# Reordered passage from mixer to feed-forward part, and up products of 512 columns with edge columns kept by VectorE

## Chip, cores and metric

One Trainium2 chip, 8 NeuronCores, each with its own batch element and no traffic between the cores. The metric is the device time in microseconds (us) of the slowest core. PE is TensorE, DVE VectorE, ACT ScalarE, POOL GpSimd, SP SyncE, whose queue issues nearly all DMAs of the part that matters here.

## What is computed

One layer of a hybrid encoder on x of 4096 rows by 1024, per core (reference, cut):

```python
x1 = x  + rmsnorm(merged @ w_out) * g_post_mix        # merged: gated sum of retention and SGU, from h = rmsnorm(x)
h2  = rmsnorm(x1, g_pre_ffn)
hid = h2 @ w_up                                        # 1024 -> 5632 channels
hid = conv1d(hid, conv_w, kernel 3, padding 1) + conv_b # depthwise along the rows
a, b = split(hid)
y  = x1 + rmsnorm((gelu(a) * b) @ w_down) * g_post_ffn  # 2816 -> 1024
```

## The kernel before, in words

The order of work is written out by hand, engine by engine (`sync_prog`, `tensor_prog`, `scalar_prog`, `vector_prog`, `gpsimd_prog`), with semaphores between them. Three stages follow each other.

1. A backward sweep over 32 chunks of 128 rows (keys, values, SGU values, backward retention states).
2. The mixer, 8 tiles of 512 rows (`for j in range(NST + 1)`). A tile does the Q and U products, the output projection WO of the tile before it, then gates G, AR and AS (`t` 0 to 23) with retention and spatial products between them, then 8 pairs SO and RO (`b` 0 to 7). Which of the 8 PSUM banks a product takes is planned by `place`: each kind of product goes round a list of banks, and waits for the last reader of the bank it gets. G, AR and AS share `BULK` (0, 1, 2, 3); scores S, state updates F, spatial products SP and transposes YT share `SMALL` (4, 5); SO and RO use `BIG`.
3. The feed-forward part. Its unit is a step K: one block of 128 of the 5632 channels for one tile of 512 rows. 44 steps make a tile, there are 8 tiles, and 11 steps (`PER`) make a period P. In a step PE does `up` (L732 to L748), ACT the first tap of the convolution plus bias (L1117) and, in every second step, the gelu (L1121), DVE the two other taps (L1378), POOL the product of the two halves (L1581). From period 4 on, PE also does 4 products of `down` per step for the tile before. In each period one chunk of x1 is read, normalised (`square2`, `normed2` on ACT, `front` on POOL), transposed on PE (`front`, L728) and written on DVE to the tile buffer HB by `hb_write` (L1136). At the end of a chunk of output DVE (L1387) and POOL (L1590) apply norm and residual, and SP stores it.

An up tile needs one row on each side of its 512 for the convolution, so HB holds 514 columns, and the product is made in two halves of 258 columns, two PSUM banks (a pair) for one step:

```python
for t in range(2):
    for kb in range(8):
        ins = e.matmul(up_pair(K)[:, t * 512:t * 512 + 258], lhsT=WUP[ch // 4]...,
                       rhs=HB[j % 2][:, kb, t * 256:t * 256 + 258], start=(kb == 0), stop=(kb == 7))
```

In tile 1 (K under 44) the steps go round three pairs and wait for DVE's step K - 3; later they have two pairs and wait for K - 2, since banks 4 to 7 belong to `down`. `halos` (L1144, L1147) copies the outer columns between the two HB buffers.

At the passage from stage 2 to 3, the last mixer tile also does the fronts of chunks 0 to 4 (after pairs b = 3 to 7). Then come all 8 WO products, and behind them the up steps. SP loads the up weights from `preload`, and after the last x1 rows are stored, one up block, a row of weights, one more up block, the whole down weight WDN in two DMAs of 2.8 MB (L670), and only then the x1 chunks of the feed-forward part (`load_x1`, L569) except chunk 5.

Of the kernel before, what the change touches and what calls it, by code (L numbers as in the profile page):

```python
# [49 lines left out]
def build_nc():  # L50
# [46 lines left out]
    with ExitStack() as cm:  # L97
# [77 lines left out]
        with ExitStack() as p2:  # L175
# [29 lines left out]
            WDN = sb2("WDN", [128, NJ, D], BF16)  # L205
            HB = [HB0, HB1]
# [52 lines left out]
            d_gp, d_z, d_zst = sem("d_gp"), sem("d_z"), sems("d_zst", 2)  # L259
# [4 lines left out]
            f_act, f_xa, f_fs, f_ds = sem("f_act"), sem("f_xa"), sem("f_fs"), sem("f_ds")  # L264
# [76 lines left out]
            ALL, BIG, BULK, SMALL = tuple(range(8)), (0, 1, 2, 3, 6, 7), (0, 1, 2, 3), (4, 5)  # L341
# [32 lines left out]
            for j in range(NST + 1):  # L374
# [5 lines left out]
                if j > 0:  # L380
                    for c in range(CPS):
                        for n in range(2):
                            place(('WO', j - 1, c, n), BIG if j < NST else (6, 7, 4, 5, 2, 3), v_x1,
                                  8 * (j - 1) + 2 * c + n + 1)
# [4 lines left out]
                for t in range(-1, 24):  # L389
                    if 0 <= t < 8:  # L390
                        place(('G', j, t), BULK, v_g, 8 * j + t + 1)
                    elif 8 <= t < 16:
                        place(('AR', j, t - 8), BULK, a_tr, 8 * j + t - 8 + 1)
                    elif t >= 16:
                        place(('AS', j, t - 16), BULK, a_ts, 8 * j + t - 16 + 1)
                    c = (t + 1) // 5
                    i = 4 * j + c
                    if (t + 1) % 5 == 0 and c < CPS:
                        place(('S', i), SMALL, v_PT, i + 1)
                        if i < KV0:  # L400
                            place(('F', i, 0), SMALL, v_R, kv_val(KV0 + i, 0))
                    c = t // 5
                    i = 4 * j + c
                    if t % 5 == 0 and c < CPS and i < KV0:
                        place(('F', i, 1), SMALL, v_R, kv_val(KV0 + i, 1))
# [45 lines left out]
            def sync_prog(e):  # L451
# [122 lines left out]
                def preload():  # L574
# [21 lines left out]
                    load_xr(NST - 1, 3)  # L596

# [68 lines left out]
                e.dma_start(out=gpostffn[:], in_=rows[1:2, :].to_broadcast([128, D])).then_inc(d_gp, 16)  # L666
                e.wait_ge(p_wo, 8 * NST)
                load_up(10)
                for g in range(2):
                    e.dma_start(out=WDN[:, g * 11:(g + 1) * 11, :].rearrange("p j c -> p (j c)"),  # L670
# [978 lines left out]
```

## Time and profile before

| | us |
|---|---|
| median of 3 runs (lowest, highest) | 2276.05 (2273.83, 2515.53) |
| profiled execution: span of its slowest core (core 5) | 2272.4 |
| spans of the 8 cores in it | 2253.9 to 2272.4 |
| PE busy, PE weight loads busy | 2191.2, 1319.1 |
| DVE busy | 1342.1 |
| ACT busy | 985.1 |
| POOL busy | 938.2 |

The profile gives no time of its own for the profiled execution apart from the span of the slowest core. Busy times are unions of an engine's instructions. Matmuls overlap in the pipeline, so that the length shown for one of them is more than the distance to the next; distances between starts are what counts. [idle <- X] ahead of an instruction says how long its engine had nothing to do, and who ended that.

### The profile page before, as it was taken

The numbers are of one execution on the slowest core, as the hardware profiler recorded it, in microseconds if no ns is written. First come the engines' busy times: TensorE is split into PE (matmuls) and PEld (weight loads), VectorE is DVE, ScalarE is ACT, GpSimd is POOL, SyncE is SP. The second block draws the span as 40 slices with busy tenths as digits, with TensorE's granted clock in tenths as the row PEclk, the third lists the DMA queues.
The fourth block names the chain that finished last, engine by engine and source line by source line (L and its number), as shares of the span: only waits on it lengthen the run. The fifth ranks groups of instructions, "written<-read, shape, count | busy, mean of one in ns | idle before, by whom it ended". The sixth has DMA issues, their size and how long they took to land.

```text
span 2272.4 us, 41088 instructions; the slowest of 8 cores (2253.9 to 2272.4 us)
## 1 busy us (share of the span) xinstructions
PE 2191.2 (96%) x14069; PEld 1319.1 (58%) x14069; DVE 1342.1 (59%) x2219; ACT 985.1 (43%) x1689; POOL 938.2 (41%) x1641
## 2 busy tenths in 40 slices
PE   2999999999999999999999979999999999999998
PEld 1544444545454545454545467777777777777774
DVE  1675667465555555565646467666666666666662
ACT  2795553323242424141414346544545445554442
POOL 2444445243434343434343334444444444444443
PEclk8999999999999999999999999999999999999999
DMA  9999997989998989888665950011111111111112
GB/s 190 226 208 219 239 178 173 212 299 205 293 219 271 216 265 222 267 218 266 205 232 165 341 205 29 29 57 57 56 57 57 56 57 57 57 57 38 39 37 76
DMA packets 112584, 360.77 MB, mean 159 GB/s; under 512 B 9856, under 2 KB 43776, under 8 KB 91776
## 3 DMA queue, kind: packets, MB, share of 16 engines
q1 hardware_dynamic: 78144, 319.83, 44.1%
q0 software_dynamic: 34240, 38.31, 13.4%
q8 instruction: 121, 1.98, 0.4%
q14 instruction: 79, 0.65, 0.1%
HBM read 325.89 MB, written 100.40 MB: 188 GB/s over the span
## 4 chain that ended last, share of the span: by engine, by line
PE 85%; DMA 6%; DVE 4%; issue 2%; POOL 2%; ACT 1%; SPq 0%; DVEq 0%; POOLq 0%; ACTq 0%
PE pb L696 29%; PE pb L745 24%; PE pb L689 14%; PE pb L763 13%; DMA z_scr<-kT 3%; DMA T<-w_in 2%; DMA xb<-x_scr 1%; PE pb L703 1%; DVE acc L1378 1%; PE pb L710 1%; DVE st L1312 1%; PE pb L728 1%; DVE R L1206 0%; PE pb L869 0%; DVE yr L1335 0%
## 5 line engine op out<-in xcount | busy, mean ns | idle before, releaser
L1378 DVE SCALAR_TENSOR_TENSOR acc<-pb,cw,acc 128x512 f32<-128x512 f32 x704 | 525.2, 750 | 325.2 <-ACT acc L1117 286.9
L745 PE MATMUL pb<-HB,WUP 128*128 128x258 bf16 x5632 | 673.5, 273 | 15.2 <-DVE acc L1378 14.4
L745 PEld LDWEIGHTS pb<-HB,WUP 128*128 128x128 bf16 x5632 | 546.6, 97 | 157.8 <-issue 23.0
L696 PE MATMUL pb<-hT,wbuf 128*128 128x512 bf16 x2304 | 529.5, 379 | 0.0
L1581 POOL TENSOR_TENSOR actT<-acc 128x128 bf16<-128x128 f32 x704 | 298.7, 456 | 496.7 <-DVE acc L1378 480.1
L1117 ACT ACTIVATE acc<-pb,cb,cw 128x512 f32<-128x512 f32 x352 | 274.0, 779 | 408.8 <-PE pb L745 408.8
L763 PE MATMUL pb<-WDN,actT 128*128 128x512 bf16 x1408 | 354.3, 379 | 0.0
L696 PEld LDWEIGHTS pb<-hT,wbuf 128*128 128x128 bf16 x2304 | 218.9, 98 | 232.9 <-issue 1.0
L763 PEld LDWEIGHTS pb<-WDN,actT 128*128 128x128 bf16 x1408 | 136.5, 98 | 100.5
L1548 POOL TENSOR_TENSOR sg<-tmp 128x512 bf16<-128x512 f32 x64 | 80.9, 1264 | 210.3 <-DVE tmp L1346 210.3
L1206 DVE SCALAR_TENSOR_TENSOR R<-R,dc,pb 128x256 f32<-128x256 f32 x240 | 100.5, 476 | 50.2 <-PE pb L710 49.8
L1029 ACT ACTIVATE kT<-pb 128x512 bf16<-128x512 bf16 x32 | 19.1, 598 | 236.6 <-PE pb L703 236.6
L696 PE MATMUL pb<-yr,wbuf 128*128 128x512 bf16 x512 | 121.0, 379 | 0.0
L696 PE MATMUL pb<-T,wbuf 128*128 128x512 bf16 x512 | 120.9, 379 | 0.0
L689 PE MATMUL pb<-wbuf,sg 128*128 128x512 bf16 x512 | 113.5, 383 | 2.0 <-POOL sg L1548 2.0
L689 PE MATMUL pb<-T,yr 128*128 128x512 bf16 x384 | 91.0, 395 | 24.8 <-DMA T<-w_in 21.1
L1121 ACT ACTIVATE acc<-acc 128x512 f32<-128x512 f32 x176 | 109.4, 621 | 11.2 <-DVE acc L1378 11.2
L1527 POOL TENSOR_SCALAR smr<-mv 128x4 f32<-128x4 f32 x32 | 6.1, 191 | 241.0 <-DVE mv L1318 241.0
L1344 DVE SCALAR_TENSOR_TENSOR tmp<-T,pb 128x512 f32<-128x512 bf16 x64 | 44.0, 688 | 90.5 <-PE pb L696 85.9
L689 PE MATMUL pb<-T,hT 128*128 128x512 bf16 x384 | 87.0, 384 | 4.6 <-DVE tmp L1234 4.6
L689 PEld LDWEIGHTS pb<-wbuf,sg 128*128 128x128 bf16 x512 | 50.5, 99 | 63.5 <-issue 4.3
L696 PEld LDWEIGHTS pb<-yr,wbuf 128*128 128x128 bf16 x512 | 50.1, 98 | 60.4
(153 smaller groups left out, 2623.8 us busy)
## 6 DMA issues: line engine op xcount, KB each, us to landing
wbuf<-wblk SPq DMA_DIRECT2D x117, 1024.0 KB, 9.9
xb<-x_scr SPq DMA_DIRECT2D x62, 512.0 KB, 4.1
out<-xb SPq DMA_DIRECT2D x32, 512.0 KB, 2.7
sg<-x SPq DMA_DIRECT2D x22, 512.0 KB, 13.0
wup_b<-w_up POOLq DMA_DIRECT2D x11, 1024.0 KB, 24.3
WUP<-wup_b SPq DMA_DIRECT2D x11, 1024.0 KB, 14.2
xr<-x SPq DMA_DIRECT2D x16, 512.0 KB, 8.4
yr<-x SPq DMA_DIRECT2D x16, 512.0 KB, 13.1
```

What stands on the lines that cost most here:

```text
L689: ins = e.matmul(bank(*key), lhsT=lhs[:, kb, c * 128:(c + 1) * 128], rhs=w[:, kb, :], start=(kb == 0), stop=(kb == 7))
L696: ins = e.matmul(bank(*key), lhsT=w[:, kb, (b % 4) * 128:(b % 4) * 128 + 128], rhs=rhs[:, kb, :], start=(kb == 0), stop=(kb == 7))
L703: ins = e.transpose(bankt(*key)[:, kb * 128:(kb + 1) * 128], src[:, kb * 128:(kb + 1) * 128], identb[:])
L745: ins = e.matmul(up_pair(K)[:, t * 512:t * 512 + 258], lhsT=WUP[ch // 4][:, kb, (ch % 4) * 128:(ch % 4) * 128 + 128], rhs=HB[j % 2][:, kb, ...
L763: ins = e.matmul(banks[4 + 2 * (P % 2) + n], lhsT=actT[:, q, :], rhs=WDN[:, jj, n * 512:(n + 1) * 512], start=(jj == 0), stop=(jj == NJ - 1))
L1117: act(out=acc[2 * (p % 2) + half][:], in_=up_pair(K)[:].rearrange("p (t n) -> p t n", t=2)[:, :, 0:256], func=AF.Identity, bias=cb[:, ch:c ...
L1121: act(out=a[:], in_=a[:], func=AF.Gelu_apprx_tanh)._wait_ge(f_cv, 2 * K).then_inc(f_ga, 1)
L1206: stt(out=R32[:, h, :], in0=R32[:, h, :], scalar=dc[:, d0 + h:d0 + h + 1], in1=src, op0=ALU.mult, op1=ALU.add).then_inc(v_R, 1)
L1344: stt(out=tmp[2 * (b % 2)][:], in0=ts_[:, b, :], scalar=1.0, in1=bank('SO', j, b), op0=ALU.add, op1=ALU.mult)._wait_ge(p_so, n + 1).then_i ...
L1378: stt(out=a[:], in0=u[:, :, tap:tap + 256], scalar=cw[:, ch, tap:tap + 1], in1=a[:], op0=ALU.mult, op1=ALU.add).then_inc(f_cv, 1)
L1548: tt(out=mT[:, b, :], in0=tmp[2 * (b % 2)][:], in1=tmp[2 * (b % 2) + 1][:], op=ALU.add)._wait_ge(v_m2, n + 1).then_inc(g_m, 1)
L1581: ins = tt(out=actT[:, slot[j, i, c4][0], :], in0=acc[2 * (p % 2)][:, c4 // 2, r], in1=acc[2 * (p % 2) + 1][:, c4 // 2, r], op=ALU.mult)
```

## The change

Four things, all in the code printed above.

- **Up products.** From tile 2 on a step makes one product of 512 columns (HB columns 2 to 513) in a single bank; four banks go round, and a step waits for DVE's step K - 4. The product is then one row late against the output, so the last two columns of each block are kept in a new tile `edge` by a DVE copy (also in tile 1), and DVE adds the two left columns in instructions of their own. `halos` loses its copy from the other HB.
- **Passage.** Fronts of chunks 0 to 4 move one pair earlier; up steps 0 and 1 go ahead of WO, steps 2 and 3 behind its first two chunks, with ACT's and DVE's parts of them placed to match; the step that follows starts at s = 4. WO uses banks 4 to 7. x1 chunks 5 to 7 are loaded in `preload`; WDN goes in four DMAs, two of them behind a later x1 load.
- **Mixer banks.** AR and AS go round three banks (0, 1, 2), and from t = 8 on the small products have three (4, 5, 3).
- **End.** The last `down` makes its left 512 columns first and then the right; ACT squares each half when it is there, DVE instead of POOL adds the right half, and the two halves are stored apart.

```diff
+            edge = ring2("edge", 2, [128, 2 * NJ, 2])
...
             def up_pair(K):
-                return pairs[K % 3 if K < STEPS else K % 2]
+                return pairs[K % 2 if K < 4 else (0, 2, 1)[(K - 4) % 3]]
+
+            def up_bank(K):
+                return banks[(K + 2) % 4]
 
             def up_free(K):
-                if K < STEPS:
-                    return K - 3
-                return K - 2
+                if K < 4:
+                    return K - 2
+                if STEPS <= K < STEPS + 4:
+                    return STEPS - 2 + (K - STEPS) // 2
+                return {4: 2, 5: -1, 6: 3}.get(K, K - 3 if K < STEPS else K - 4)
...
-            ALL, BIG, BULK, SMALL = tuple(range(8)), (0, 1, 2, 3, 6, 7), (0, 1, 2, 3), (4, 5)
+            ALL, BIG, SMALL = tuple(range(8)), (0, 1, 2, 3, 6, 7), (4, 5)
+            GBANKS, ABANKS, SMALL3 = (0, 1, 2, 3), (0, 1, 2), (4, 5, 3)
...
-                        place(('AS', j, t - 16), BULK, a_ts, 8 * j + t - 16 + 1)
+                        place(('AS', j, t - 16), ABANKS, a_ts, 8 * j + t - 16 + 1)
+                    few = SMALL if t < 8 else SMALL3
...
-                    for g in (1, 8, 3, 9):
+                    for g in range(FRONT0, FRONT0 + 3):
+                        load_x1('f', g)
+                    for g in (1, 8, 3):
                         load_up(g)
-                    load_x1('f', FRONT0)
...
+                load_dn(0)
+                load_dn(1)
                 for P in range(NPER):
...
+                    if P == 2:
+                        load_dn(2)
+                        load_dn(3)
...
-                    for t in range(2):
+                    for t in range(2 if j == 0 else 1):
                         for kb in range(8):
+                            ins = e.matmul(up_pair(K)[:, t * 512:t * 512 + 258] if j == 0 else up_bank(K),
...
+                                           rhs=HB[j % 2][:, kb, t * 256:t * 256 + 258] if j == 0 else HB[j % 2][:, kb, 2:514],
...
+                    if j == NST:
+                        e.wait_ge(f_halo, 2)
+                        e.wait_ge(f_hb, FRONT0)
+                        up(0, 0)
+                        up(0, 1)
...
+                            if j == NST and c < 2:
+                                up(0, c + 2)
...
-                        g = b - 3
-                        if j == NST - 1 and g >= 0:
+                        g = b - 2
+                        if j == NST - 1 and 0 <= g < FRONT0:
...
+                def conv(K):
...
+                    if j == 0:
+                        u = up_pair(K)[:].rearrange("p (t n) -> p t n", t=2)
+                        stt(out=a[:], in0=u[:, :, 1:257], scalar=cw[:, ch, 1:2], in1=a[:], op0=ALU.mult,
+                            op1=ALU.add).then_inc(f_cv, 1)
+                        e.tensor_copy(out=edge[1][:, ch, :], in_=up_pair(K)[:, 768:770])
+                        stt(out=a[:], in0=u[:, :, 2:258], scalar=cw[:, ch, 2:3], in1=a[:], op0=ALU.mult,
+                            op1=ALU.add)._wait_ge(f_cv, 2 * K + 1).then_inc(f_cv, 1)
+                        return
+                    a = a[:].rearrange("p t n -> p (t n)")
+                    u = up_bank(K)
+                    was = edge[j % 2]
+                    stt(out=a[:, 0:1], in0=was[:, ch, 1:2], scalar=cw[:, ch, 1:2], in1=a[:, 0:1], op0=ALU.mult, op1=ALU.add)
+                    stt(out=a[:, 1:512], in0=u[:, 0:511], scalar=cw[:, ch, 1:2], in1=a[:, 1:512], op0=ALU.mult,
+                        op1=ALU.add).then_inc(f_cv, 1)
+                    if j + 1 < NT:
+                        e.tensor_copy(out=edge[(j + 1) % 2][:, ch, :], in_=u[:, 510:512])
+                    stt(out=a[:, 2:512], in0=u[:, 0:510], scalar=cw[:, ch, 0:1], in1=a[:, 2:512], op0=ALU.mult,
+                        op1=ALU.add)._wait_ge(f_cv, 2 * K + 1)
+                    stt(out=a[:, 0:2], in0=was[:, ch, :], scalar=cw[:, ch, 0:1], in1=a[:, 0:2], op0=ALU.mult,
+                        op1=ALU.add).then_inc(f_cv, 1)
...
+                            if d == NC2 - 1:
+                                e.wait_ge(*xready('y', d))
+                                t = xbuf('y', d)[:, 512:1024]
+                                tt(out=t, in0=t, in1=yt[1][:, :], op=ALU.add)._wait_ge(f_y, 2 * d + 2).then_inc(f_xl, 1)
```

PE, from the last SO/RO pairs of the mixer into the feed-forward part, before (L696 with T and yr are SO and RO, L689 is WO, L745 an up product, L728 the transposes of a front, 16 up products a step):

```order
L696 MATMUL pb<-T,wbuf 128x512 x8
L696 MATMUL pb<-yr,wbuf 128x512 x8
L728 MATMUL pb<-identb,q_xn 128x128 x8
L689 MATMUL pb<-wbuf,sg 128x512 x64
L745 MATMUL pb<-HB,WUP 128x258 x160
L728 MATMUL pb<-identb,q_xn 128x128 x8
L745 MATMUL pb<-HB,WUP 128x258 x112
```

And now, the same place (L722, L754, L715 and L772 are these four in the changed file):

```order
L754 MATMUL pb<-identb,q_xn 128x128 x8
L722 MATMUL pb<-T,wbuf 128x512 x8
L722 MATMUL pb<-yr,wbuf 128x512 x8
L772 MATMUL pb<-HB,WUP 128x258 x32
L715 MATMUL pb<-wbuf,sg 128x512 x16
L772 MATMUL pb<-HB,WUP 128x258 x16
L715 MATMUL pb<-wbuf,sg 128x512 x16
L772 MATMUL pb<-HB,WUP 128x258 x16
L715 MATMUL pb<-wbuf,sg 128x512 x32
L772 MATMUL pb<-HB,WUP 128x258 x96
```

The last front went ahead of the last pair, and four steps moved in front of and between the WO chunks.

SP's queue, from the last weights of WO to the first x1 chunks of the feed-forward part, before:

```order
L530 DMA wbuf<-wblk 128x4096 x2
L572 DMA WUP<-wup_b 128x4096 x4
L569 DMA xb<-x_scr 128x1024
L572 DMA WUP<-wup_b 128x4096 x2
L553 DMA yr<-x 128x1024 x2
L558 DMA x_scr<-xr 128x1024 x2
L558 DMA x_scr<-yr 128x1024 x2
L572 DMA WUP<-wup_b 128x4096
L666 DMA gpostffn<-rows 128x1024
L572 DMA WUP<-wup_b 128x4096
L670 DMA WDN<-wdn_b 128x11264 x2
L569 DMA xb<-x_scr 128x1024 x7
```

And now:

```order
L538 DMA wbuf<-wblk 128x4096 x2
L577 DMA xb<-x_scr 128x1024 x3
L580 DMA WUP<-wup_b 128x4096 x5
L561 DMA yr<-x 128x1024 x2
L580 DMA WUP<-wup_b 128x4096
...
L681 DMA WDN<-wdn_b 128x5120
L681 DMA WDN<-wdn_b 128x6144
L577 DMA xb<-x_scr 128x1024
L681 DMA WDN<-wdn_b 128x5120
L681 DMA WDN<-wdn_b 128x6144
L577 DMA xb<-x_scr 128x1024 x4
```

Three x1 chunks now go ahead of the up weights, and half of WDN behind the next one.

DVE, in the last period of a feed-forward tile (from tile 2 on), behind `hb_write` of the chunk that goes to `stash` (L1378 are the two taps of a step, 8 of them four steps), before:

```order
L1136 TENSOR_TENSOR stash<-pb,gcol 128x1024
L1144 COPY HB<-HB 128x8
L1147 COPY HB<-stash 128x8
L1378 SCALAR_TENSOR_TENSOR acc<-pb,cw,acc 128x512 x8
L1365 COPY HB<-stash 128x8x128
```

And now, with the first of those four steps in full:

```order
L1203 TENSOR_TENSOR stash<-pb,gcol 128x1024
L1211 COPY HB<-stash 128x8
L1352 SCALAR_TENSOR_TENSOR acc<-edge,cw,acc 128x1
L1353 SCALAR_TENSOR_TENSOR acc<-pb,cw,acc 128x511
L1356 COPY edge<-pb 128x2
L1357 SCALAR_TENSOR_TENSOR acc<-pb,cw,acc 128x510
L1359 SCALAR_TENSOR_TENSOR acc<-edge,cw,acc 128x2
```

Two instructions a step became five, three of them with one or two columns, and the copy L1144 is gone.

## Rows read from the trace of the kernel before

**Rows 1.** Windows: length, busy (count) of PE, PEld, DVE, ACT, POOL, PEclk, DMA share, GB/s

```profile
600.00:1250.00 650.00, 647.27 (x3575) 325.05 (x3574) 367.56 (x683) 219.03 (x438) 250.85 (x330) 1.00 0.81 235
1500.00:1600.00 100.00, 99.86 (x779) 74.06 (x778) 64.60 (x89) 49.95 (x79) 46.67 (x99) 1.00 0.14 52
```

**Rows 2.** Timeline of PE, one period and a bit: start, length, count [idle before]

```profile
1426.53 1.92 PE L745 MATMUL pb<-HB,WUP 128*128 128x258 bf16 x16
...
1447.51 1.92 PE L745 MATMUL pb<-HB,WUP 128*128 128x258 bf16 x16
...
1449.72 1.03 PE L763 MATMUL pb<-WDN,actT 128*128 128x512 bf16 x4
1450.82 1.92 PE L745 MATMUL pb<-HB,WUP 128*128 128x258 bf16 x16
```

**Rows 3.** Timeline of PE at the end of the gates in the mixer

```profile
903.96 3.62 PE L696 MATMUL pb<-hT,wbuf 128*128 128x512 bf16 x16
907.41 1.89 PE L696 MATMUL pb<-T,wbuf 128*128 128x512 bf16 x8
```

**Rows 4.** Timeline of DVE in the feed-forward part

```profile
2192.16 1.61 DVE L1378 SCALAR_TENSOR_TENSOR acc<-pb,cw,acc 128x512 f32<-128x512 f32 x2 [1.01 <-ACT acc L1117]
...
2204.18 1.40 DVE L1387 SCALAR_TENSOR_TENSOR junk<-pb,sd,gpostffn 128x512 f32<-128x512 f32 x2
```

**Rows 5.** Groups by shape on DVE: count | busy, mean ns of one | idle before

```profile
L1136 DVE TENSOR_TENSOR HB<-pb,gcol 128x1024 bf16<-128x1024 bf16 x25 | 30.4, 1217 | 0.0
...
L1144 DVE COPY HB<-HB 128x8 bf16<-128x8 bf16 x7 | 3.0, 428 | 0.0
...
L1147 DVE COPY HB<-stash 128x8 bf16<-128x8 bf16 x7 | 1.2, 178 | 0.0
```

**Rows 6.** Timeline of PE from the last mixer tile to the second up tile

```profile
1289.94 15.66 PE L689 MATMUL pb<-wbuf,sg 128*128 128x512 bf16 x64 [1.98 <-POOL sg L1548]
...
1312.62 12.48 PE L745 MATMUL pb<-HB,WUP 128*128 128x258 bf16 x112 [1.73 <-DVE acc L1378]
...
1347.61 3.60 PE L745 MATMUL pb<-HB,WUP 128*128 128x258 bf16 x16 [10.76 <-DVE acc L1378]
...
1393.61 0.61 PE L728 MATMUL pb<-identb,q_xn 128*128 128x128 bf16 x8 [1.31 <-ACT q_xn L946]
...
1402.05 1.92 PE L745 MATMUL pb<-HB,WUP 128*128 128x258 bf16 x16 [0.62 <-DVE acc L1378]
1403.81 1.03 PE L763 MATMUL pb<-WDN,actT 128*128 128x512 bf16 x4
```

**Rows 7.** Timeline of the DMA queue on SP in the same stretch

```profile
1315.02 1.51 SPq L670 DMA_DIRECT2D WDN<-wdn_b  x2
1316.68 101.02 SPq L569 DMA_DIRECT2D xb<-x_scr  x7
```

**Rows 8.** Timeline of ACT in the same stretch

```profile
1343.94 1.06 ACT L938 ACTIVATE q_xn<-xb 128x1024 bf16<-128x1024 f32 x1 [12.23 <-DMA xb<-x_scr]
```

**Rows 9.** Waits of PE in the mixer: us in total, times, longest

```profile
PE pb L710 <- DVE yr L1335: 3.1, 8, 0.4
```

**Rows 10.** Timeline of PE in one mixer tile, third chunk of retention

```profile
876.72 0.39 PE L845 MATMUL pb<-qT,kT 128*128 128x128 bf16 x4
877.50 0.38 PE L710 MATMUL pb<-v,kz 128*128 128x256 bf16 x2 [0.40 <-DVE yr L1335]
```

**Rows 11.** Timeline of ACT: the last read of the gates in that tile

```profile
907.61 0.60 ACT L1066 ACTIVATE T<-pb 128x512 bf16<-128x512 f32 x1 [1.13 <-PE pb L696]
```

**Rows 12.** Timeline of all engines at the end of the program

```profile
2225.18 38.15 PE L763 MATMUL pb<-WDN,actT 128*128 128x512 bf16 x176
...
2259.94 9.83 SPq L678 DMA_DIRECT2D out<-xb  x2
...
2266.88 2.48 POOL L1590 TENSOR_TENSOR xb<-xb,junk 128x512 f32<-128x512 f32 x2 [0.86 <-DVE junk L1387]
```

More of the change, by code:

```diff
@@ L596, in preload @@
                     load_xr(NST - 1, 3)
+                    load_up(9)
                 load_rope(0)
@@ L665, in sync_prog, with load_dn @@
                 load_up(4)
-                e.dma_start(out=gpostffn[:], in_=rows[1:2, :].to_broadcast([128, D])).then_inc(d_gp, 16)
+                e.dma_start(out=gpostffn[:], in_=rows[1:2, :].to_broadcast([128, D])).then_inc(d_c2w, 16)
                 e.wait_ge(p_wo, 8 * NST)
                 load_up(10)
-                for g in range(2):
-                    e.dma_start(out=WDN[:, g * 11:(g + 1) * 11, :].rearrange("p j c -> p (j c)"),
-                                in_=wdn_b[:, g * 11 * D:(g + 1) * 11 * D]).then_inc(d_dn, 16)
+                def load_dn(q):
+                    lo, hi = DNP[q], DNP[q + 1]
+                    e.dma_start(out=WDN[:, lo:hi, :].rearrange("p j c -> p (j c)"),
+                                in_=wdn_b[:, lo * D:hi * D]).then_inc(d_dn, 16)
+                load_dn(0)
+                load_dn(1)
                 for P in range(NPER):
@@ L675, in sync_prog @@
                         load_x1('y', final_of(P + 1))
-                    if d is not None:
+                    if d == NC2 - 1:
+                        for n in range(2):
+                            if n == 0:
+                                e.wait_ge(f_xa, 2 * d + 1)
+                            else:
+                                e.wait_ge(f_xl, 1)
+                            e.dma_start(out=out[d * 128:(d + 1) * 128, n * 512:(n + 1) * 512],
+                                        in_=xbuf('y', d)[:, n * 512:(n + 1) * 512]).then_inc(
+                                            d_ost[use['y', d] % 3], 16)
+                    elif d is not None:
                         e.wait_ge(f_xa, 2 * d + 2)
@@ L679, in sync_prog @@
                             d_ost[use['y', d] % 3], 16)
-                    if P + 1 < NPER and front_of(P + 1) is not None:
+                    if P + 1 < NPER and front_of(P + 1) is not None and front_of(P + 1) >= FRONT0 + 3:
                         load_x1('f', front_of(P + 1))
+                    if P == 2:
+                        load_dn(2)
+                        load_dn(3)
                 for b in range(3):
-                    e.wait_ge(d_ost[b], 16 * sum(1 for d in nth_final if use['y', d] % 3 == b))
+                    e.wait_ge(d_ost[b], 16 * sum(2 if d == NC2 - 1 else 1 for d in nth_final if use['y', d] % 3 == b))
             def tensor_prog(e):
@@ L1023, in scalar_prog, with tap0, gelu @@
                     e.wait_ge(d_zst[b], 16 * (NCHUNK - CPS) // 2)
+                def tap0(K):
+                    j, k = divmod(K, STEPS)
+                    i, half = divmod(k, 2)
+                    p = NJ * j + i
+                    ch = half * NJ + i
+                    if p >= 2:
+                        e.wait_ge(f_act, p - 1)
+                    if j == 0:
+                        u, tap = up_pair(K)[:].rearrange("p (t n) -> p t n", t=2)[:, :, 0:256], 0
+                    else:
+                        u, tap = up_bank(K).rearrange("p (t n) -> p t n", t=2), 2
+                    act(out=acc[2 * (p % 2) + half][:], in_=u, func=AF.Identity, bias=cb[:, ch:ch + 1],
+                        scale=cw[:, ch, tap:tap + 1])._wait_ge(f_up, K + 1).then_inc(f_acc, 1)
+                def gelu(p):
+                    a = acc[2 * (p % 2)]
+                    act(out=a[:], in_=a[:], func=AF.Gelu_apprx_tanh)._wait_ge(f_cv, 4 * p + 2).then_inc(f_ga, 1)
                 for j in range(NST + 1):
@@ L1273, in vector_prog @@
                         rotary(j)
+                    else:
+                        e.wait_ge(d_c2, 32)
+                        e.wait_ge(v_m2, 8 * NST)
+                        e.wait_ge(p_ro, 8 * NST)
+                        conv(0)
+                        conv(1)
                     if j > 0:
@@ L1587, in gpsimd_prog @@
                             e.wait_ge(xready('y', d)[0], xready('y', d)[1])
-                            for n in range(2):
+                            for n in range(1 if d == NC2 - 1 else 2):
                                 t = xbuf('y', d)[:, n * 512:(n + 1) * 512]
```

129 lines of the change are left out of this document (67 added, 62 removed).

## Prediction

> **What bounds the kernel now.** I read the stages first, then one step of the stage that is longest, then the places where PE waits. The windows [rows 1] show PE busy 647.27 of 650 us in the mixer and 99.86 of 100 in the feed-forward part, at a granted clock of 1.00, with DVE at 65% there, ACT at 50% and POOL at 47%. PE is the bound in both, so an edit pays by the PE time that it removes, and costs nothing on another engine until that engine is late for PE.
>
> The PE timeline gives the length of a feed-forward step. Starts of up products at 1426.53 and 1447.51 are eight steps apart: 20.98 / 8 = 2.622 us for 16 up matmuls of 258 columns and 4 down matmuls of 512 [rows 2]. A matmul of 512 columns costs (907.41 - 903.96) / 16 = 0.2156 us from start to start [rows 3]. So the 4 down matmuls are 0.862 and the 16 up ones 1.760, 0.110 each. There is a small extra in some periods: behind the down products at 1449.72 the next up starts at 1450.82, 1.10 later instead of 0.86 [rows 2]. The step waits there for DVE's step K - 2, which stands behind `hb_write`. I count 12 of these, 0.24 each, 2.9 us.
>
> The other place is the passage. From the end of the fronts (about 1288.0) to the first down product at 1403.81 [rows 6] lie 115.8 us. The work in it is 64 WO matmuls (13.8), 704 up matmuls (77.4) and 32 transposes (four groups of 0.45 = 1.8), 93.0 us. So 22.8 us are lost. The rows show where: 1.98 before WO, because the last pair has to pass DVE and POOL; WO itself in 15.66 where 13.8 is due, at a clock of 1.2 GHz at its start; 1.73 at 1312.62 for DVE's first steps, which stand behind the WO residuals; 10.76 at 1347.61, followed by one step in 3.60 instead of 1.9, again at the lower clock; 1.31 at 1393.61 and 0.62 at 1402.05 [rows 6]. The large one is a DMA: ACT stood 12.23 us for the x1 chunk [rows 8], which is queued on SP at 1316.68 right behind the two WDN loads [rows 7].
>
> **The change, part by part.**
>
> *Up products, tiles 2 to 8.* 8 matmuls of 512 columns take 8 x 0.2156 = 1.725 us instead of 1.760. That is 0.035 a step, over 7 x 44 = 308 steps 10.8 us. The hold of 0.24 goes too, since four banks let PE run to K - 4: 2.9 us. I take 13 together. Bounds: 9 if the holds stay at a new place, 14.
>
> What hides the three small DVE instructions: today a step's pair takes 1.61 us on DVE [rows 4]. Per step come the residual pair 1.40 / 11 and `hb_write` 1.217 / 11 [rows 4, 5], 0.24. That makes 1.85 of 2.59. The trace has nothing of one or two columns on DVE with a PSUM source; the nearest are copies of 8 columns a partition, mean 178 ns (L1147) and 428 ns (L1144) [rows 5]. These lengths include the overlap with the instruction before, so an instruction may cost less in the queue, down to nothing for the copy, which can sit in the gap in which the second tap waits for the first. With 0.178 each, DVE needs 1.85 + 0.53 = 2.38 us and stays below PE. I take nothing. The upper end is a rival below.
>
> The Trainium skill (VectorE: DVE Perf Modes, section The TRN2 errata) speaks against cutting work into small pieces: each VectorE instruction pays a fixed cost, about 151 cycles at 0.96 GHz for one with two fp32 inputs. An estimate from that page is 0.16 us an instruction; by it DVE would need 2.33 us a step here and the sum would stay as it is. The trace agrees as far as it goes, with 178 ns for the nearest small copy.
>
> *Passage.* Steps 0 and 1 now run where PE waited 1.98. The fronts that they read are done one pair earlier, their weights were asked for before the WO weights, and POOL's last sum is done when WO begins, so this wait and the slow start of WO go: 3.8. With x1 chunks 5 to 7 in ahead of WDN, the 10.76 and the slow step behind it (1.7) go: 12.5. The 1.73 changes its place. Steps 0 to 3 are converted early, but step 4's first tap needs POOL's first product, which stands behind the last WO root; The same chain of squares, root and first norm product takes 3.5 us at the end of the program (PE done at 2225.18 + 38.15 = 2263.33, POOL released by DVE at 2266.88) [rows 12]. With the second norm product (0.7), two additions and a copy to HB (some 1.7) and the two taps (1.6), less 0.7 for the square of the left half, which is early here, DVE ends step 4 about 6.8 after the last WO product, while PE has work for 5.3 (three steps). So step 7 waits 1.5. The waits at 1393.61 and 1402.05 stay, with some 1.5 in small ones beside them. One comes back: the odd period whose front was held by the DMA has the same order on POOL (product before the root of the front) as the one at 1393.61, so it will wait some 1.4 of its own. For the 44 edge copies in this tile I add 1. Left over: 1.5 + 1.3 + 0.6 + 1.5 + 1.4 + 1 = 7.3, rounded up to 8. Gain 22.8 - 8 = 15. Bounds: 9 (first tile held by DVE, another drop of the clock) and 19.
>
> *Mixer.* With the third small bank the state update at 877.50 no longer waits for the transposes' bank. It started 0.78 behind the scores at 876.72, of which 4 matmuls of 128 columns explain 0.22, so 0.56 goes, eight times [rows 9, 10]: 4.5. Against it, three banks for AR and AS turn by one from tile to tile (16 products over 3 banks), while SO always begins in bank 0. In tiles 1, 4 and 7 the last AS product is in that bank, and SO must wait for ACT's read: today SO starts at 907.41 and the read ends at 908.21 [rows 3, 11], so 0.85 with the signal, three times: 2.6. Net gain 2. Bounds: +5 if SO never waits, -2 if it waits in all eight.
>
> *End.* Today the four last down blocks take 38.15 us. After them come two squares, three POOL operations, DVE's pair, POOL's two additions at 2266.88 for 2.48, and the store; the span ends at 2272.4 [rows 12]. With the left half squared during the right one's products and DVE adding the right half, 0.8 of squares and 1.2 of POOL go. Gain 2, bounds 1 and 3; two stores in place of one of 512 KB take nothing back.
>
> **Sum.** 13 + 15 + 2 + 2 = 32 us. The span of the profiled execution is 2272.4, which gives 2240.4. The median of the runs shown is 3.6 above it, so I predict 2244.0. That is 1.4% less, below the 2% that a measurement here can tell from no change.
>
> **Rivals.**
>
> *A. VectorE becomes the bound in tiles 2 to 8 (slower).* The place is DVE's step of five instructions. It decides from (2.59 - 1.85) / 3 = 0.247 us an instruction. For it speaks the 8-column copy L1144 with a mean of 428 ns [rows 5], more than twice its neighbour; against it, that this one reads what `hb_write` has just written, and that 178 is below the limit. At 0.428 DVE needs 1.85 + 1.28 = 3.13 us a step, 0.51 over today's 2.622; 308 x 0.51 = 157, with the other three parts 157 - 19 = 138 us slower: 2414.
>
> *B. The first tile is held by DVE.* There a PE step is 1.76, a period 11 x 1.76 + 0.45 = 19.8. DVE needs 11 x 1.61 + 1.22 = 18.9 in it, with the copy at 0.178 in full 20.9. Then each of the four periods is 1.1 longer and none of the small waits is caught up, some 8 us more in all: 2252. Against it, that the copy fits in the gap between the taps. By the Trainium skill (VectorE: DVE Perf Modes, section The TRN2 errata; 120 cycles and the columns for a PSUM source, an estimate of 0.13 us) the period would be 20.3, and the time 2250; the trace has no such copy.
>
> *C. The mixer pays for its banks.* SO waits 0.85 in all eight tiles, and the update waits on for another reader: +6.8 instead of -2, 2253. For it, that each tile's last AS read ends 0.8 behind SO's start; against it, the turn of the banks.
>
> *D. The passage keeps its stall.* If the half of WDN that now goes behind one x1 load still delays the next chunk, 12.5 us stay: 2257. WDN took the queue from 1315 on, and ACT got its chunk at 1343.94 [rows 7, 8]; half the bytes would be there in half the time, a period before that chunk is needed, which speaks against it.
>
> **How the numbers follow.** Forecast 0.66, with its own range 2237 to 2250; A 0.05, B 0.14, C 0.07, D 0.05; 0.03 is for more gain than 45 us, that is other terms at their best and something unseen. B, C and D lie inside 2%. The bounds of the terms sum to 41 and 17 us, thus 2235 and 2259. The range is 2235 to 2260, which leaves out A and little else. Faster by over 2% 0.03, within 2% 0.92, slower by over 2% 0.05.
>
> **What would show it.** Right: between starts of up products in the steady part 2.59 us a step, no 1.10 behind down; DVE's step at 2.0 to 2.4 busy and idle left; no PE wait above 2 us from the last mixer pair to the first down product, that stretch some 15 us shorter; ACT without the 12 us for x1; in tiles 1, 4, 7 a wait of PE on ACT before SO, none on L1335; 6 to 7.5 us from the last down matmul to the end. Wrong: PE waiting for DVE in tiles 2 to 8 (A) or in each step of the first (B), a granted clock below 1.00 after a new stall, or an ACT wait for x1 (D).

## The result, and the profile after

The changed kernel takes 2247.89 us (median of 4 runs, lowest 2246.62). Against the kernel before, run beside it on the same chip, the ratio is 0.9875 with a 95% interval of 0.9858 to 0.9891: 28 us less, where 32 were forecast. It is a gain clear of its own error, and below the 2% bound. Runs in which half of the chip had a lower clock (2446.56 us here) are left out of the ratio; without that run the median is 2246.69.

In the profiled execution core 6 is the slowest, with a span of 2245.1 where it was 2272.4. Its page begins:

```profile
PE 2165.7 (96%) x11390; PEld 1080.2 (48%) x11605; DVE 1475.2 (66%) x3137; ACT 982.5 (44%) x1689; POOL 937.9 (42%) x1640
```

PE has 11390 records here and 11605 on other cores: some are missing, so PE's busy time is read a little low. DVE is busy for 1475.2 instead of 1342.1.

Spans are a poor measure of this change, because the cores reach the mixer at different times. Distances between the same events inside a core are a much better one. I took them from the starts of PE's instructions, on all eight cores (medians; the ends of a range are over the cores):

```
us between                                        before                 after
start of trace -> first spatial product           376.1 to 391.6         373.9 to 393.0
first -> last spatial product (mixer)             847.15                 845.53
last spatial product -> first down product        162.9 (160.8 to 165.2) 150.0 (149.7 to 150.7)
first down product -> last up product             821.17                 811.20
last up product -> last matmul                     37.88                  37.99
last matmul -> end                                  9.42                   7.56
```

All but the first and the third line agree within 0.4 us over the cores (but for one tail of 8.1). On the slowest cores the sum is 1.7 + 15.2 + 10.3 - 0.1 + 1.9 = 29.0, and 1.6 of it is lost again, because core 6 reached the mixer at 393.0 and core 5 before at 391.4. That is the 27.3 between the spans. (The record of the first down product is one of those missing on core 6, so 0.2 of the 10.3 belong to the 15.2.)

The windows of core 6 that answer [rows 1], with the same columns:

```profile
600.00:1250.00 650.00, 643.92 (x3511) 325.64 (x3580) 367.88 (x684) 218.75 (x440) 251.38 (x330) 1.00 0.80 237
...
1500.00:1600.00 100.00, 99.47 (x472) 45.84 (x480) 80.58 (x204) 51.49 (x85) 45.45 (x100) 1.00 0.13 48
```

PE is the bound in both stages as before. DVE went from 65 to 81% in the second, 2.1 us of a step of 2.60.

The timeline of PE in a period, against [rows 2]:

```profile
1447.59 1.90 PE L772 MATMUL pb<-HB,WUP 128*128 128x512 bf16 x8
1449.33 1.03 PE L802 MATMUL pb<-WDN,actT 128*128 128x512 bf16 x4
...
1460.59 1.90 PE L772 MATMUL pb<-HB,WUP 128*128 128x512 bf16 x7
1462.33 0.61 PE L754 MATMUL pb<-identb,q_xn 128*128 128x128 bf16 x8
1462.78 1.03 PE L802 MATMUL pb<-WDN,actT 128*128 128x512 bf16 x4
1463.64 1.90 PE L772 MATMUL pb<-HB,WUP 128*128 128x512 bf16 x8
```

Five steps take 13.00, a step 2.600; it was 2.622, and 2.59 was forecast. Behind the transposes the down products take 0.86, and up starts at once: the 1.10 of [rows 2] is gone. But the 8 up products take 1.74 (1447.59 to 1449.33), not 1.725.

The timeline of PE over the passage, against [rows 6]:

```profile
1287.71 3.68 PE L772 MATMUL pb<-HB,WUP 128*128 128x258 bf16 x32
1291.44 3.40 PE L715 MATMUL pb<-wbuf,sg 128*128 128x512 bf16 x15
...
1316.05 3.68 PE L772 MATMUL pb<-HB,WUP 128*128 128x258 bf16 x32 [2.04 <-DVE acc L1346]
1320.06 1.92 PE L772 MATMUL pb<-HB,WUP 128*128 128x258 bf16 x16 [0.33 <-DVE acc L1346]
...
1329.98 5.44 PE L772 MATMUL pb<-HB,WUP 128*128 128x258 bf16 x48 [0.47 <-DVE acc L1346]
1336.80 0.61 PE L754 MATMUL pb<-identb,q_xn 128*128 128x128 bf16 x8 [1.38 <-ACT q_xn L995]
...
1378.20 0.61 PE L754 MATMUL pb<-identb,q_xn 128*128 128x128 bf16 x8 [1.25 <-ACT q_xn L995]
...
1386.53 1.92 PE L772 MATMUL pb<-HB,WUP 128*128 128x258 bf16 x16 [0.57 <-DVE acc L1346]
```

The wait ahead of WO and its slow start are gone, and so are the 10.76 and the slow step behind them. What stays is 2.04 before step 7 (just over the 2 us that the prediction gave as the longest wait), a front's transposes late in both odd periods (1.38 and 1.25), and small waits. The waits of ACT in that stretch no longer name a DMA:

```profile
ACT q_xn L995 <- POOL sf L1523: 5.5, 2, 2.8
```

Waits of PE in the mixer, 400 to 1270, against [rows 9], and the end of the program on PE, POOL, DVE and SP, against [rows 12]:

```profile
PE pb L722 <- ACT T L1143: 2.3, 3, 0.8
PE pb L736 <- DVE PT L1401: 0.6, 1, 0.6
PE pb L932 <- DVE tmp L1423: 0.4, 2, 0.2
```

```profile
2235.75 2.11 PE L784 MATMUL pb<-WDN,actT 128*128 128x512 bf16 x8
...
2240.69 1.26 POOL L1679 TENSOR_TENSOR xb<-xb,junk 128x512 f32<-128x512 f32 x1 [0.86 <-DVE junk L1471]
2241.30 1.20 DVE L1477 TENSOR_TENSOR xb<-xb,junk 128x512 f32<-128x512 f32 x1
2242.03 0.88 SPq L696 DMA_DIRECT2D out<-xb  x2
```

PE waits three times for ACT ahead of SO, no more for the transposes' bank. At the end POOL's 2.48 has become 1.26, with DVE's half beside it.

### The profile page after: what moved, and what is told of

It is laid out like the page before. It is cut to its first block, busy times and chain, and to the rows that moved or that the text cites. A ratio compares the mean times of both kernels' runs of the same rounds, so it can differ in the third digit from the quotient of the medians.

```text
span 2245.1 us, 36567 instructions; the slowest of 8 cores (2226.5 to 2245.1 us)
## 1 busy us (share of the span) xinstructions
PE 2165.7 (96%) x11390; PEld 1080.2 (48%) x11605; DVE 1475.2 (66%) x3137; ACT 982.5 (44%) x1689; POOL 937.9 (42%) x1640
## 4 chain that ended last, share of the span: by engine, by line
PE 89%; DMA 6%; DVE 2%; issue 1%; POOL 1%; ACT 1%; SPq 0%; DVEq 0%; ACTq 0%; POOLq 0%
PE pb L722 32%; PE pb L772 25%; PE pb L802 13%; PE pb L715 12%; DMA z_scr<-kT 4%; DMA T<-w_in 2%; PE pb L729 1%; PE pb L736 1%; PE pb L915 1%; PE pb L932 1%; PE pb L754 1%; PE pb L918 1%; PE pb L921 1%; DVE acc L1343 0%; PE pb L784 0%
## 5 line engine op out<-in xcount | busy, mean ns | idle before, releaser
L772 PE MATMUL pb<-HB,WUP 128*128 128x512 bf16 (+1 forms) x3117 | 660.6, 355 | 6.4 <-DVE acc L1346 3.6
L722 PE MATMUL pb<-hT,wbuf 128*128 128x512 bf16 x2237 | 521.1, 379 | 3.5
L1670 POOL TENSOR_TENSOR actT<-acc 128x128 bf16<-128x128 f32 x704 | 300.0, 458 | 469.9 <-DVE acc L1359 422.5
L772 PEld LDWEIGHTS pb<-HB,WUP 128*128 128x128 bf16 x3168 | 308.7, 98 | 308.9 <-issue 5.7
L802 PE MATMUL pb<-WDN,actT 128*128 128x512 bf16 x1334 | 340.5, 379 | 1.6
L722 PEld LDWEIGHTS pb<-hT,wbuf 128*128 128x128 bf16 x2304 | 219.5, 98 | 232.0 <-issue 0.6
L1357 DVE SCALAR_TENSOR_TENSOR acc<-pb,cw,acc 128x510 f32<-128x510 f32 x308 | 230.6, 749 | 1.6
L1353 DVE SCALAR_TENSOR_TENSOR acc<-pb,cw,acc 128x511 f32<-128x511 f32 x308 | 228.0, 740 | 0.0
L802 PEld LDWEIGHTS pb<-WDN,actT 128*128 128x128 bf16 x1364 | 131.7, 97 | 156.3
L1352 DVE SCALAR_TENSOR_TENSOR acc<-edge,cw,acc 128x1 f32<-128x1 f32 x308 | 98.0, 318 | 157.8 <-ACT acc L1085 157.6
L722 PE MATMUL pb<-T,wbuf 128*128 128x512 bf16 x504 | 120.6, 379 | 2.8 <-ACT T L1143 2.3
L722 PE MATMUL pb<-yr,wbuf 128*128 128x512 bf16 x499 | 120.2, 379 | 0.7
L1090 ACT ACTIVATE acc<-acc 128x512 f32<-128x512 f32 x176 | 109.3, 621 | 17.5 <-DVE acc L1346 10.3
L715 PE MATMUL pb<-T,yr 128*128 128x512 bf16 x369 | 88.9, 399 | 27.6 <-DMA T<-w_in 21.4
L715 PE MATMUL pb<-wbuf,sg 128*128 128x512 bf16 x499 | 111.1, 379 | 0.7
L715 PE MATMUL pb<-T,hT 128*128 128x512 bf16 x368 | 84.3, 384 | 5.2 <-DVE tmp L1298 4.4
## 6 DMA issues: line engine op xcount, KB each, us to landing
WUP<-wup_b SPq DMA_DIRECT2D x11, 1024.0 KB, 15.3
```

The lines of the kernel that those rows point to most:

```text
L715: ins = e.matmul(bank(*key), lhsT=lhs[:, kb, c * 128:(c + 1) * 128], rhs=w[:, kb, :], start=(kb == 0), stop=(kb == 7))
L722: ins = e.matmul(bank(*key), lhsT=w[:, kb, (b % 4) * 128:(b % 4) * 128 + 128], rhs=rhs[:, kb, :], start=(kb == 0), stop=(kb == 7))
L772: ins = e.matmul(up_pair(K)[:, t * 512:t * 512 + 258] if j == 0 else up_bank(K), lhsT=WUP[ch // 4][:, kb, (ch % 4) * 128:(ch % 4) * 128 + ...
L802: ins = e.matmul(banks[4 + 2 * (P % 2) + n], lhsT=actT[:, q, :], rhs=WDN[:, jj, n * 512:(n + 1) * 512], start=(jj == 0), stop=(jj == NJ - 1))
L1090: act(out=a[:], in_=a[:], func=AF.Gelu_apprx_tanh)._wait_ge(f_cv, 4 * p + 2).then_inc(f_ga, 1)
L1352: stt(out=a[:, 0:1], in0=was[:, ch, 1:2], scalar=cw[:, ch, 1:2], in1=a[:, 0:1], op0=ALU.mult, op1=ALU.add)
```

## Experiments: where the missing 3 us of the up products are

The step came out at 2.600 where 2.59 was forecast, 3 us over 308 steps. The distances between starts of successive up matmuls in the changed kernel, by the row kb of HB (means over 307 steps), are not alike:

```
kb          0      1      2      3      4      5      6      7
after    0.2159 0.2200 0.2184 0.2150 0.2150 0.2199 0.2184 0.2150
```

The pattern repeats after four rows of 514 columns (1028 bytes; the start moves by 4 modulo 16). Two kernels tell whether the place of the row does it: align520, with this edit for HB0 and HB1, and pitch520, the same with `b[:, :, 0:514]`.

```diff
-            HB0 = sb2("HB_0", [128, 8, 514], BF16)
+            HB0 = sb2("HB_0", [128, 8, 520], BF16)
-            HB = [HB0, HB1]
+            HB = [b[:, :, 6:520] for b in (HB0, HB1)]
```

> The changed kernel, with rows of HB 520 columns apart instead of 514 and the data 6 columns further in, so that the 512 columns of an up product begin at a multiple of 16 bytes in every row. Theory (place of the moving operand): in the changed kernel the distance from one up matmul to the next goes 0.2159, 0.2200, 0.2184, 0.2150 us and again the same with the row of HB, mean 0.2172, while it is 0.2150 to 0.2156 for matmuls of the same size with other operands. With every row alike and aligned all eight are 0.2150, a step is 2.58 us instead of 2.60, and 308 steps give back about 5 us: 2242 to 2243, ratio 0.985. Rival (something else makes these matmuls longer, such as reads of PSUM by ACT and DVE beside them): the four values stay as they are, time 2248, ratio 0.9875.

> The changed kernel with rows of HB 520 columns apart, the data where they were in the row. Every row then begins at the same place modulo 16 bytes, 4 bytes behind the aligned one. Theory (place of the moving operand): the pattern over the rows goes, all eight distances are alike, at one of the four values now seen (0.2150 to 0.2200); if it is the 0.220 of one of the rows, the time is 6 us longer than that of the changed kernel, if 0.215 5 us shorter. Rival (not the place): the pattern with the row stays.

```
kb              0      1      2      3      4      5      6      7
align520     0.2159 0.2158 0.2157 0.2159 0.2159 0.2159 0.2159 0.2158
pitch520     0.2159 0.2174 0.2150 0.2150 0.2176 0.2150 0.2150 0.2174
```

Both take 808.12 from the first down product to the last up product, 3.1 us less than 811.20. The ratios to before, 0.9866 (0.9848 to 0.9883) and 0.9863 (0.9845 to 0.988), are too coarse to tell 3 us from 0.9875; the stage shows them. So the place of the rows counts, as the theory had it: with the aligned rows all eight are alike, at 0.2158, as are the 512-column matmuls of the mixer (also 0.2158 over a whole trace). It is not the 0.2150 that I expected, and the gain is 3.1, not 5. With pitch520 every row starts at the same place modulo 16 bytes, and yet a pattern stayed, of another period and with a mean of 0.2160: the start modulo 16 alone is not the rule. What the rule is, and why some matmuls come at 0.2150, stays open. The Trainium skill (VectorE: DVE Perf Modes, section The TRN2 errata) has 6 cycles and the columns at 2.4 GHz for a matmul. An estimate from that page is 0.2158 for 512: the aligned rows agree, the rows of 514 take 0.2172 on average.

## Experiments: the parts alone

**The order of the DMAs.** Of the passage's edits only this one, on the kernel before:

```diff
-                    for g in (1, 8, 3, 9):
+                    for g in range(FRONT0, FRONT0 + 3):
+                        load_x1('f', g)
+                    for g in (1, 8, 3):
                         load_up(g)
-                    load_x1('f', FRONT0)
```

(the loads of chunks 6 and 7 go from their periods, and block 9 behind the last x rows).

> The kernel before with one edit: x1 chunks 5 to 7 are loaded in preload, ahead of the up blocks 1, 8, 3, the last up block goes behind; WDN stays in two DMAs. Theory: the wait of 10.8 us for the x1 chunk and the slow step behind it (1.7) go, 11 to 12.5 us less: 2264, ratio 0.9945. Of it nothing is lost for the undivided WDN, since chunk 8 is needed only near the end of the first tile, some 20 us after WDN is in. Rival (the division of WDN is what matters): a new wait of some us for chunk 8 and less than 8 us gained.

Ratio 0.9952 (0.9934 to 0.997). The passage fell from 162.9 to 153.3 (152.1 to 154.0 over the cores). Its PE timeline has the ordinary wait of an odd period where the stall was:

```profile
1334.93 5.45 PE L747 MATMUL pb<-HB,WUP 128*128 128x258 bf16 x48 [0.57 <-DVE acc L1380]
1341.88 0.61 PE L730 MATMUL pb<-identb,q_xn 128*128 128x128 bf16 x8 [1.50 <-ACT q_xn L948]
```

The median gain is 9.6, not 12.5: 12.5 was read on core 5, where the stall was longest (10.8, against 8.1 to 10.1 on the others); the stall went and the odd period's own wait of 1.5 came, as the prediction had it. In this kernel the division of WDN is not needed: chunk 8 was in time without it.

**The up products.** The kernel before with `edge`, `conv`, the four banks (`up_bank(K)` is `banks[K % 4]`) and the single product, and no other edit.

> The kernel before with the up products of 512 columns, their edge columns and the four banks from tile 2 on, and nothing else of the change. Theory: the gain of this part does not hang on the others: the step in tiles 2 to 8 is 2.600 us as in the changed kernel, the 12 holds of 0.24 go, 10 us less than before: 2266, ratio 0.9955; the 44 edge copies in tile 1 add 0 to 1. Rival (the new passage takes part in it, by where DVE stands when tile 2 begins): under 7 us.

Ratio 0.9964 (0.9943 to 0.9984). Tiles 2 to 8 take 811.20, exactly as in the whole change; the passage 161.7, with the stall in it:

```profile
1348.91 3.60 PE L751 MATMUL pb<-HB,WUP 128*128 128x258 bf16 x16 [11.40 <-DVE acc L1291]
```

The up products do not need the other parts for their gain.

**Two banks instead of four.** In the changed kernel:

```diff
             def up_bank(K):
-                return banks[(K + 2) % 4]
+                return banks[2 + K % 2]
...
-                return {4: 2, 5: -1, 6: 3}.get(K, K - 3 if K < STEPS else K - 4)
+                return {4: 2, 5: -1, 6: 3}.get(K, K - 3 if K < STEPS else K - 2)
```

(steps 44 and 45 wait for step 42).

> The changed kernel with the up products of tiles 2 to 8 in two banks instead of four, so that a step waits for DVE's step K - 2 as before the change. Theory of the prediction (the twelve holds of 0.24 went because of the four banks): they come back, 3 us or a little more, since DVE's step has the small instructions now: 814 to 816 for tiles 2 to 8 instead of 811.2. Rival (the holds went because a single bank is read sooner, the number of banks does nothing): 811.2.

831.04, 19.8 us more. The theory had the direction and missed the size (3 us or a little more), the rival missed both. The timelines of PE, ACT and DVE at one such place:

```profile
1437.42 1.03 PE L802 MATMUL pb<-WDN,actT 128*128 128x512 bf16 x4
1439.50 1.90 PE L772 MATMUL pb<-HB,WUP 128*128 128x512 bf16 x8 [1.06 <-DVE acc L1359]
```

```profile
1435.34 1.15 ACT L995 ACTIVATE q_xn<-xb,sf 128x1024 bf16<-128x1024 f32 x1 [2.62 <-POOL sf L1523]
1436.39 0.76 ACT L1085 ACTIVATE acc<-pb,cb,cw 128x512 f32<-128x512 f32 x1
```

```profile
1437.26 0.53 DVE L1352 SCALAR_TENSOR_TENSOR acc<-edge,cw,acc 128x1 f32<-128x1 f32 x1 [2.52 <-ACT acc L1085]
...
1439.14 0.21 DVE L1359 SCALAR_TENSOR_TENSOR acc<-edge,cw,acc 128x2 f32<-128x2 f32 x1
```

ACT stood 2.62 us for the root of a front, which POOL does behind the step's product. So its first tap is late, DVE waits 2.52, and with only two banks PE waits for DVE's K - 2. This also corrects the prediction, which put the holds of before down to `hb_write`. They lie in the odd periods from 5 to 25, eleven and not twelve, where a product stands at s = 2 ahead of the front on POOL. The timelines of ACT and DVE before, just ahead of the hold of [rows 2], have the same waits, and no `hb_write` (L1136) in DVE's way:

```profile
1447.15 1.15 ACT L946 ACTIVATE q_xn<-xb,sf 128x1024 bf16<-128x1024 f32 x1 [2.14 <-POOL sf L1435]
```

```profile
1449.06 3.12 DVE L1378 SCALAR_TENSOR_TENSOR acc<-pb,cw,acc 128x512 f32<-128x512 f32 x4 [2.35 <-ACT acc L1117]
```

ACT waits for that root eleven times between 1420 and 2200 (23.6 us in all). This cause is read from the timelines; no run moves the root in a kernel with two banks. In before the chain cost 0.24 a time. With DVE's small instructions it costs 1.2, and some more waits come with it. The four banks are what pays for the small instructions.

**POOL's order.** In the changed kernel the block `if s == 2 + late(P) ...: front(front_of(P))` on POOL stands ahead of the product of step s instead of behind it.

> The changed kernel; POOL does the root of a front at the head of step s = 2 of its period instead of behind that step's product. Theory: in periods 1 and 3 the two waits of PE ahead of the front's transposes (1.5 and 1.4 us) go, because the root has been ready for its work since ACT's square and only stood behind the product in POOL's queue: the stretch from the last spatial product to the first down product is 2.5 to 3 us shorter (147.3 instead of 150.0). Rival (DVE is what is late in the first tile, and the wait only comes out at another place): under 1 us.

```profile
1331.05 5.44 PE L772 MATMUL pb<-HB,WUP 128*128 128x258 bf16 x48 [0.27 <-DVE acc L1346]
1336.33 0.61 PE L754 MATMUL pb<-identb,q_xn 128*128 128x128 bf16 x8
...
1376.06 0.61 PE L754 MATMUL pb<-identb,q_xn 128*128 128x128 bf16 x8
```

Both waits ahead of the transposes are gone; the passage takes 147.5 in the median (146.3 to 149.5 over the cores) instead of 150.0, as expected. The ratio of 0.9873 (0.9828 to 0.9918) is too coarse to show it.

**The banks of the mixer.** In the changed kernel, in the plan:

```diff
                     few = SMALL if t < 8 else SMALL3
+                    if t == 7:
+                        turn[ABANKS], turn[SMALL3] = 2, 0
```

> The changed kernel; at t = 8 of every mixer tile the turn of the three banks of AR and AS and of the three small ones starts anew, so that the last AS product is always in bank 2 and SO begins in bank 0, free for long. Theory: the three waits of 0.94 us ahead of SO (tiles 1, 4, 7) and the two of 0.38 ahead of a spatial product (tiles 3, 6) go, and nothing comes in their place: the mixer is 3.5 us shorter (842.0 from the first spatial product to the last instead of 845.5), the rest as it was: 2244.5. Rival (a reader that is late anyway: the wait moves to the next product that asks for the bank): under 1.5 us.

On cores 4 to 7 the mixer takes 842.7 to 842.9, 2.8 less (cores 0 to 3 take 843.5 to 848.9, at a granted clock of 0.988 to 0.993 over their spans, against 0.995 to 0.998). PE's waits for ACT ahead of SO are gone, and those of 0.38 too. The rest of the 3.5 was taken by a short wait of 0.15 ahead of the first transposes, which the changed kernel has in three tiles and this one in all eight.

## Experiments: VectorE's room

**Without the edge copy in tile 1**, so that the two left columns of each block of tile 2 lack their neighbours:

```diff
-                        e.tensor_copy(out=edge[1][:, ch, :], in_=up_pair(K)[:, 768:770])
+                        if K == 0:
+                            e.memset(edge[1][:], 0.0)
```

> The changed kernel without the 44 edge copies of tile 1; edge starts as zeros, so the two left columns of each block of tile 2 miss their neighbours. The theory that the copy sits in the gap between DVE's two taps: each costs 0.12 us of DVE's time, in stretches where DVE sets the pace of the first tile, and the stretch from the last spatial product to the first down product gets 0 to 1.5 us shorter. Rival B of the prediction (the first tile is held by DVE with the copy): 4 us or more shorter.

The passage takes 149.25, 0.7 less. All 44 copies together cost 0.7; rival B falls.

**More small instructions in tiles 2 to 8.** For n = 6 and 12, behind the first tap of each step:

```diff
+                    for q in range(n):
+                        e.tensor_copy(out=extra[:, n * (K % 3) + q, :], in_=u[:, 510:512])
```

> The changed kernel with six more copies of two columns from PSUM on DVE in each step of tiles 2 to 8. DVE is busy 405 of 500 us there (1600 to 2100), 2.11 of each 2.60 us step, and a copy takes 0.12 us of its queue. Theory (VectorE has room for about four more small instructions a step): six take 0.72, DVE's step is 2.83, PE waits in each step, tiles 2 to 8 are 60 to 80 us longer than 811.2. Rival (small instructions take nothing, they sit in gaps): no more than 5 us longer.

> The changed kernel with twelve more copies of two columns on DVE in each step of tiles 2 to 8. With six more, the six took 0.40 us of the queue together (0.067 each, not 0.12) and 0.24 us of idle time a step were left, 4 us more in all. Theory (VectorE becomes the bound when its queue is full, and a copy takes 0.067): twelve are 0.17 us a step too many, 308 x 0.17 = 50 us more than 811.2, with a spread of 30 to 70. Rival (the copies keep fitting into gaps): under 10 us more.

Windows 1600 to 2100 of core 3 in both (columns as in [rows 1]), and DVE's timeline with twelve:

```profile
1600.00:2100.00 500.00, 498.19 (x2390) 227.26 (x2389) 455.28 (x2134) 253.34 (x399) 228.63 (x493) 1.00 0.14 53
```

```profile
1600.00:2100.00 500.00, 466.71 (x2148) 210.81 (x2147) 474.78 (x2928) 221.85 (x360) 207.87 (x447) 0.95 0.14 52
```

```profile
1600.32 0.15 DVE L1357 COPY edge<-pb 128x2 f32<-128x2 f32 x1
1600.39 0.88 DVE L1359 COPY extra<-pb 128x2 f32<-128x2 f32 x12
1601.19 0.74 DVE L1360 SCALAR_TENSOR_TENSOR acc<-pb,cw,acc 128x510 f32<-128x510 f32 x1
1601.85 0.81 DVE L1362 SCALAR_TENSOR_TENSOR acc<-edge,cw,acc 128x2 f32<-128x2 f32 x1
1602.57 1.30 DVE L1353 SCALAR_TENSOR_TENSOR acc<-edge,cw,acc 128x1 f32<-128x1 f32 x1
```

Six more cost 4.0 us in tiles 2 to 8 (815.16), where I expected 60 to 80: here my theory fell and its rival held. Twelve copies stand in the queue for 0.80 us (1600.39 to 1601.19), 0.067 each, although each is shown with 0.14. Twelve more cost 75 us (886.48), above the 30 to 70 of the expectation; PE now idles, the granted clock falls to 0.95, and PE's waits go through the fronts (44.0 us for ACT's `q_xn`). How the 75 divide between these was not tried. The bound exists, then, at six to twelve instructions more than the change has.

## The whole again, and a faster version

The changed kernel once more, and with it `best`: the changed kernel with the edits of align520, pin_banks and front_first together.

> The changed kernel itself, unchanged, beside the next one on the same chip. All theories: mixer 845.5, last spatial product to first down product 150.0, tiles 2 to 8 811.2, last down products 38.0, tail 7.6 us; ratio 0.987 to 0.988. The end of stage 1 is between 374 and 395 us by core and run.

> The changed kernel with three edits together: rows of HB aligned (520 apart, data 6 columns in), the turn of the small banks started anew in every mixer tile, POOL's root of a front ahead of the step's product. Theory: each acts in its own stage, so they add: tiles 2 to 8 808.1 (-3.1), mixer 842.7 (-2.8), passage and first tile 147.5 (-2.4), together 8.3 us less than the changed kernel, ratio to before about 0.984. Rival (they disturb each other, by where DVE and ACT stand at the passage): under 6 us.

```
                 ratio to before (95%)      mixer    passage   tiles 2 to 8
after_again   0.9881 (0.9865 to 0.9898)    845.53    149.95      811.20
best          0.984  (0.9825 to 0.9854)    842.67    146.33      808.12
```

`best` takes 2240.51 us. The two ratios are 0.0041 apart, 9.3 us, and the stages say the same: 2.9 + 3.6 + 3.1 = 9.6. They add, where 8.3 was expected; the passage gives 1.2 more than front_first's median alone, and as much as its best core. Left in its passage are DVE's waits, the longest of 2.0 us; the waits of PE from 400 to 1400:

```profile
PE pb L774 <- DVE acc L1348: 3.5, 5, 2.0
PE pb L738 <- DVE PT L1403: 0.6, 1, 0.6
```

## Why the prediction was right or wrong

**Up products: 13 forecast, 10.0 measured. This is the step that failed: the price of a matmul of an up product.** I took 0.2156 for a matmul of 512 columns from the mixer [rows 3]. Rows of HB that are 514 columns apart make it 0.2172 on average: 8 x 0.0016 = 0.013 a step, 3.9 us of the 13.7 that the working had before rounding. With aligned rows the whole 13 are there (821.17 to 808.12). The holds went, as said, but there were eleven, 2.7 in all, and by the timelines their cause was the root of the front on POOL, not `hb_write`. And four banks are worth 20 us here, not 2.9: without them the small instructions would have made this part 10 us slower than before (831.0 against 821.2). So "I take nothing" for the small instructions had the right number for too weak a reason: that DVE's sum of 2.38 stays below PE's step does not do it. With two banks DVE was busy 394 of 500 us (core 5, 1600 to 2100), and PE waited all the same.

**Passage: 15 forecast, 15.4 on the slowest cores, 12.9 in the median over cores.** The working was made on core 5, whose stall was the longest, so its agreement holds for that core. Left over were 7.3 in the working and 7.6 in the trace of core 6 (100.6 from the end of the last pair at 1287.71 to the first down product, less 93.0 of work). The wait before step 7 was put at 1.5 and is 2.0 and 0.3; the odd period's front at 1.4, and is 1.4; the copies at 1, and cost 0.7.

**Mixer: 2 forecast, 1.6 measured.** The update's 0.56 a tile went, and SO waits in tiles 1, 4 and 7, 0.94 each where 0.85 was said. Not foreseen were two waits of 0.38 ahead of spatial products, in tiles 3 and 6.

**End: 2 forecast, 1.9 measured**, 7.6 from the last matmul's start to the end.

**Rival A** was wrong about the price. An instruction has to cost 0.247 us in the queue to matter. In the timeline of DVE in the changed kernel (core 6), away from POOL's additions:

```profile
1524.55 0.22 DVE L1352 SCALAR_TENSOR_TENSOR acc<-edge,cw,acc 128x1 f32<-128x1 f32 x1 [0.51 <-ACT acc L1085]
1524.69 0.74 DVE L1353 SCALAR_TENSOR_TENSOR acc<-pb,cw,acc 128x511 f32<-128x511 f32 x1
1525.35 0.15 DVE L1356 COPY edge<-pb 128x2 f32<-128x2 f32 x1
1525.47 0.75 DVE L1357 SCALAR_TENSOR_TENSOR acc<-pb,cw,acc 128x510 f32<-128x510 f32 x1
```

From start to start the small ones take 0.14 and 0.12, less than the 0.178 that I used. **B** fell with no_edge1. **C**: SO waits in three tiles, not in eight. **D**: x1_first shows the stall gone even with WDN whole.

## What to carry to other kernels

Price an instruction by the distance between starts where it stands, with its own operands: a matmul's by where its moving rows begin, a small VectorE instruction's by its share of the queue and not by its length. Where a change lengthens the chain of one engine, count the buffers between it and the engine that bounds the kernel: they were worth more here than the work that was saved. And when cores start a stage at different times, compare the stages and not the spans.

## What was not expected of the hardware

- Small VectorE instructions that read SBUF alone are held while POOL adds in fp32. In the changed kernel (core 6, 1600 to 2100), 33 of 379 instructions at L1352 and L1359 last over 0.5 us instead of 0.2, and 26 of these lie beside POOL's L1679; none of the 346 short ones does. A tap with one input in PSUM is not held: nine of L1357 lie beside L1679 for 0.26 to 0.68 us, and last 0.75 us as all the others do. One place, in DVE's timeline and in POOL's:

```profile
1520.55 0.70 DVE L1359 SCALAR_TENSOR_TENSOR acc<-edge,cw,acc 128x2 f32<-128x2 f32 x1
1521.51 0.97 DVE L1352 SCALAR_TENSOR_TENSOR acc<-edge,cw,acc 128x1 f32<-128x1 f32 x1 [0.26 <-ACT acc L1085]
```

```profile
1519.96 2.50 POOL L1679 TENSOR_TENSOR xb<-xb,junk 128x512 f32<-128x512 f32 x2
```

  The Trainium skill (SBUF — State Buffer, section Who interferes with whom) has it that a VectorE instruction with two SBUF inputs contends with a GpSimd one that reads SBUF, and one with a single SBUF input, outside the 2-port modes, doesn't; the trace agrees, with these counts. The seven long ones without L1679 (0.51 to 0.52) stand beside L1670, which also reads SBUF, but so do 95 short ones.
- The changed kernel reaches the mixer at 374 to 398 us, by core and by execution, in its two profiles (after and after_again). That spread of 24 us is nearly the size of the change's gain. PE waits there for the first weights (21.4 us in two waits of PE at L715 for `w_in` on core 6, 15.3 on core 3, which is there 19 us sooner), and its waits for DVE's `tmp` differ by more (9.8 against 1.2). Which core is late changes from run to run; what decides it was not tried.
